# Hybrid mLSTM and short-convolution step: GpSimd sums of weight blocks in two half-width operations

**Trace summary.** How to read it: one execution, slowest core, us unless ns; L and a number is a source line. 1 busy time by engine, 2 the same in 40 slices (tenths; PEclk the granted TensorE clock), 3 DMA queues, 4 the chain that set the end, 5 groups by cost and what they waited for, 6 DMA issues and landing times. The chain is left out here.

```text
span 2311.9 us, 41617 instructions
## 1 busy us (share of the span) xinstructions
PE 2266.1 (98%) x14531; PEld 2193.5 (95%) x14531; DVE 1692.4 (73%) x2947; ACT 1057.7 (46%) x1961; POOL 167.3 (7%) x140
## 2 busy tenths in 40 slices
PE   8999999999999999999999999999999999999998
PEld 8998999999999999999999999999999999999776
DVE  4337799999877577777768577777776857766766
ACT  4224454343445455455656445455555524323432
POOL 0011122112101000000002000100000000011000
PEclk9999999999999999999999999999999999999999
DMA  6674788677866666555684666575576767769552
GB/s 228 207 224 142 236 259 254 213 223 234 273 214 196 201 207 204 184 166 186 187 259 156 215 208 204 179 220 164 187 229 187 217 184 235 211 152 254 148 182 92
DMA packets 477630, 469.35 MB, mean 203 GB/s; under 512 B 36282, under 2 KB 390714, under 8 KB 477494
## 3 DMA queue, kind: packets, MB, share of 16 engines
q1 hardware_dynamic: 466230, 446.50, 61.8%
q0 software_dynamic: 4352, 8.46, 2.3%
q10 hardware_dynamic: 6912, 12.59, 1.6%
HBM read 319.48 MB, written 148.01 MB: 202 GB/s over the span
## 5 line engine op out<-in xcount | busy, mean ns | idle before, releaser
L1906 PE MATMUL b_g<-x_hi,w_hi 128*128 128x344 f32 (+1 forms) x3024 | 987.2, 326 | 20.2 <-DVE part L1568 7.3
L1906 PE MATMUL b_g<-x_lo,w_hi 128*128 128x344 f32 (+1 forms) x3024 | 967.2, 320 | 0.0
L1906 PE MATMUL b_g<-x_hi,w_lo 128*128 128x344 f32 (+1 forms) x3024 | 966.0, 319 | 0.0
L1906 PEld LDWEIGHTS b_g<-x_hi,w_hi 128*128 128x128 f32 x3024 | 568.8, 188 | 33.8 <-DVE part L1568 7.9
L1906 PEld LDWEIGHTS b_g<-x_lo,w_hi 128*128 128x128 f32 x3024 | 568.8, 188 | 1.7
L1906 PEld LDWEIGHTS b_g<-x_hi,w_lo 128*128 128x128 f32 x3024 | 568.8, 188 | 0.0
L1377 ACT ACTIVATE w_hi<-w_operands 128x512 fp32r<-128x512 f32 x519 | 323.1, 628 | 313.6 <-PE b_g L1906 273.0
L1534 DVE TENSOR_TENSOR w_lo<-w_operands,w_hi 128x512 fp32r<-128x512 f32 x519 | 374.1, 733 | 8.5 <-ACT w_hi L1377 7.3
L2491 PE MATMUL c_g<-act_hi_a,proj_ops 128*128 128x258 f32 x1024 | 186.9, 283 | 1.7 <-PEq L989 1.7
L1377 ACT ACTIVATE w_hi<-stages 128x512 fp32r<-128x512 f32 x216 | 132.9, 627 | 116.3 <-PE b_g L1906 87.1
L2491 PEld LDWEIGHTS c_g<-act_hi_a,proj_ops 128*128 128x128 f32 x1024 | 158.7, 189 | 2.0 <-DVE proj_ops L257 2.0
(11 more groups left out here) (315 smaller groups left out, 3020.3 us busy)
## 6 DMA issues: line engine op xcount, KB each, us to landing
w_operands<-w_in SPq DMA_DIRECT2D x282, 256.0 KB, 5.2
stages<-w_ops_d SPq DMA_DIRECT2D x36, 768.0 KB, 5.0
w_operands<-w_ops_d SPq DMA_DIRECT2D x34, 768.0 KB, 4.9
stages<-w_in SPq DMA_DIRECT2D x72, 256.0 KB, 4.0
w_operands<-w_ops_d SPq DMA_DIRECT2D x70, 256.0 KB, 6.4
w_ops_d<-w_operands SPq DMA_DIRECT2D x18, 768.0 KB, 4.0
w_ops_d<-stages SPq DMA_DIRECT2D x18, 768.0 KB, 3.5
proj_whole<-sums_d SPq DMA_DIRECT2D x46, 256.0 KB, 6.6
```

Source lines behind the costliest of these rows:

```text
L1906: last = nc.tensor.matmul(bank[:, 0:n], w[:, j, k, :], x[:, k, 0:n], start=(j < 4 and k == 0 and m == 0), stop=(k == 3 and m == 2), skip_g ...
```

**Starting point.**

| | us |
|---|---|
| median of 3 runs (lowest, highest) | 2316.66 (2312.45, 2317.73) |
| profiled execution, its own time | 2313.64 |
| profiled execution, span of the core | 2311.9 |
| TensorE busy | 2266.1 (98%) |
| VectorE busy | 1692.4 (73%) |
| ScalarE busy | 1057.7 (46%) |
| GpSimd busy | 167.3 (7%) |

**Reference program.**

```python
def layer(x, C0, n0, m0, conv0, norm_w, w_in, b_i, b_f, head_norm_w, conv_w, w_proj_m, w_proj_c, w_out):
    xn = rmsnorm(x, norm_w)
    proj = xn @ w_in
    q, k, v, i_pre, f_pre, o_pre, z_m, b_g, c_g, x_c, z_c, g_m, g_c = jnp.split(proj, offs, axis=-1)
    ...
    h, C1, n1, m1 = mlstm_chunkwise(q, k, v, ig, lf, C0.astype(f32), n0.astype(f32), m0.astype(f32))
    h = h * lax.rsqrt(jnp.mean(h * h, axis=-1, keepdims=True) + EPS)
    h = (h.reshape(B, L, D_M) * head_norm_w.astype(f32)).astype(x.dtype)
    h = h * jax.nn.sigmoid(o_pre) * jax.nn.silu(z_m)
    y_m = h @ w_proj_m
    cv, conv1 = short_conv(c_g * x_c, conv0, conv_w)
    y_c = (jax.nn.silu(z_c) * b_g * cv) @ w_proj_c
    mix = jax.nn.sigmoid(g_m) * y_m + jax.nn.sigmoid(g_c) * y_c
    out = x + mix @ w_out
    return out, C1, n1, m1, conv1
```

**Change tried.** Each of the four sums of a block, one operation on 128 partitions by 4x128 columns, is made as two operations on 2x128 columns. Only the second of the two increments the semaphore, so its counts and all waits are as they were.

```diff
             def projection_sum(b, at):
 
                 r0, r1, r2, r3, t = raw_pieces
+
+                def halves(out, x, y, op):
+                    for k in (0, 2):
+                        last = nc.gpsimd.tensor_tensor(out[:, k:k + 2], x[:, k:k + 2], y[:, k:k + 2], op)
+                    last.then_inc(q_set, 1)
+
                 if at == 0:
                     pool.wait_ge(q_in, 64 * (b + 1))
-                    nc.gpsimd.tensor_tensor(t, r1, r3, ALU.add).then_inc(q_set, 1)
+                    halves(t, r1, r3, ALU.add)
                 elif at == 1:
                     pool.wait_ge(q_set, 4 * b + 1)
-                    nc.gpsimd.tensor_tensor(r3, t, r0, ALU.subtract).then_inc(q_set, 1)
+                    halves(r3, t, r0, ALU.subtract)
                 elif at == 2:
-                    nc.gpsimd.tensor_tensor(r1, r0, r1, ALU.subtract).then_inc(q_set, 1)
+                    halves(r1, r0, r1, ALU.subtract)
                 else:
                     pool.wait_ge(q_set, 4 * b + 2)
-                    nc.gpsimd.tensor_tensor(r2, r2, r3, ALU.subtract).then_inc(q_set, 1)
+                    halves(r2, r2, r3, ALU.subtract)
```

**Effect.** The kernel needs nearly the same time, 0.4% more.

| | before | after |
|---|---|---|
| median of 15 runs each, us (lowest, highest) | 2316.26 (2312.45, 2322.92) | 2325.5 (2319.66, 2332.4) |
| ratio, 95% interval | | 1.004 (1.0032 to 1.0048) |
| profiled execution, its own time, us | 2313.64 | 2332.4 |

The kernel became 9.2 us slower. Of the 18.6 us between the spans, 4.3 us are there before the first sum starts (264.90 against 269.16 us) and do not belong to the change. From the first block's start to the last's it is 598.40 - 264.90 = 333.5 us before and 613.13 - 269.16 = 344.0 us after: 10.5 us over eleven distances between blocks, near the difference of the medians. The other 3.8 us come behind the last block's start.

What follows compares the result with a forecast made beforehand. Between 250 and 620 us the kernel was taken as bound by TensorE, busy 364.3 of 370 us. Nothing was counted on the path: 2316.7 + 0 = 2316.7 us, range 2311 to 2323.

Steps and rivals of the forecast that it cites:

- The step that failed: At TensorE, 250 to 620 us: evictions are some products ahead and no wait shows, so 0 us counted on the path.
- The hold of ScalarE: At ScalarE's store of the sums, issued 0.03 us behind the last sum: ScalarE is held by GpSimd there.
- slide of 1 to 3 us: ScalarE's next work behind its store of the sums was to start 1 to 3 us later.
- The term counted as 0: Delay reaching TensorE from the longer sums in the twelve weight blocks: 0 us added to 2316.7 us.
- The size of the block's growth: On GpSimd, four more operation starts of about 0.2 us: 0.8 us a block, about 10 us over twelve blocks.
- The looser statement of 7 to 10 us a block: GpSimd's block of sums beside VectorE was expected to take some 7 to 10 us instead of 7.
- VectorE's loss: VectorE taking turns with GpSimd on SBUF: shorter but more numerous turns, total loss about equal.
- The rival named in advance: ScalarE and VectorE clear PSUM banks too late; 1 us a block reaching TensorE gives 2328 us; chance of slower 0.12.

**Why the prediction was wrong.**

Forecast: no change, 2316.7 us with a range of 2311 to 2323 and 0.78 for "the same". Measured: 2325.5 against 2316.26 us, ratio 1.004 (1.0032 to 1.0048).

**Main cause.** The block of four sums became longer, 6.22 to 8.39 us in the mean of twelve, and ScalarE waits for its end in the middle of its own program, ahead of the stores it issues. Its next work (the high part of a weight operand, the evictions, the activations) starts about 1 us later in the third of the twelve blocks, whose timeline was followed; VectorE's operations that need it move by as much, and TensorE finds a PSUM bank not yet read. Its waits for evictions between 250 and 640 us rise from 6.4 to 14.5 us, by 8.1 us, near the 9.2 us of the medians. Runs from both sides show it. With whole sums and one small GpSimd operation of 2.7 us put ahead of the signal that ScalarE waits for, beside which VectorE ran undisturbed in all twelve blocks, the kernel took 2336.27 against 2315.15 us, with TensorE waiting at the same evictions. With the halves kept and the stores issued by GpSimd, so that ScalarE waits for no sums, it took 2307.87 against 2314.63 us; the same move of the stores with whole sums changed nothing (2314.67 us).

**The step that failed** was "TensorE has evictions some products ahead and shows no wait at this place, so I count nothing on the path". The hold of ScalarE had been found, and its slide of 1 to 3 us had been estimated about right; that it would be absorbed was taken from the absence of a wait. In the kernel before, in the third block, TensorE's product started 0.09 us behind the end of the eviction it needs. No wait was recorded, and no slack was left either: 1.0 us of delay at ScalarE was 1.0 us at VectorE's eviction and at the product. The term counted as 0 was 9.2 / 12 = 0.77 us a block.

**The size of the block's growth.** The prediction put 0.8 us on a block for eight starts in place of four, from undisturbed operations; it was 2.17 us. Undisturbed, a half takes 0.73 and a whole 1.29 us, so two halves cost 0.17 us more. Beside VectorE a half takes about 1.17 and a whole about 1.74 us, and two halves cost 0.6 us more: either is some 0.45 us longer than undisturbed, as if each operation paid its own turn behind VectorE. The looser statement of 7 to 10 us a block held.

**VectorE's loss was not equal but smaller.** The prediction had VectorE lose about as much beside halves. In the third block two of its operations on weights took 3.06 us together beside whole sums and 2.21 us beside halves, and the next one 1.78 against 1.22 us; over the whole trace its busy time fell from 1692.4 to 1684.7 us. This is a gain, and it was hidden under the hold: with the stores issued by GpSimd, halves took 2307.87 us and whole sums 2314.67 us. So the change has two effects: shorter turns beside VectorE that give back 3 to 7 us (6.8 us of the medians, of which some 3.5 us go with a higher granted clock), and a hold that costs 12 to 16 us by estimate (the 9.2 us and this gain, if the two simply add). The run with the small operation fits that: whole sums held 2.6 us longer lost 21 us, with no shorter turns to give anything back.

**The rival named in advance** was the right mechanism: ScalarE and VectorE, held longer, clear the banks too late, at a price of 12 us for 1 us a block. It was given a chance of 0.12.

The Trainium skill, page "SBUF — State Buffer", section "Who interferes with whom", says that a VectorE instruction with two SBUF inputs contends with a GpSimd instruction that reads SBUF, and that one with at most one SBUF input, outside the 2-port modes, does not. The Trainium skill, same page, section "SBUF: two separate sides", says that of two such instructions the one that starts first holds the ports for its whole length and the other fully blocks. The traces agree on the sums: a VectorE operation with two SBUF inputs took 1.78 us beside a whole sum and 1.22 us beside halves where it takes 0.68 us undisturbed, and an eviction with one input in PSUM took 0.50 us in the middle of a sum. They disagree on the small power operation, which reads two SBUF inputs: during its 2.73 us VectorE's operations were not blocked (0.68 and 0.69 us), so there the measurement decides.

**What to carry to other kernels.**

An engine that waits on a semaphore only to issue a DMA is on the path of everything behind that issue in its program; before the work in front of that semaphore is made longer, follow what the engine does next until it reaches the bottleneck. "No wait recorded" is not slack: compare the end of the producer with the start of the consumer. Shorter GpSimd operations were kinder to VectorE here (1.22 for 1.78 us) and longer in total (8.39 for 6.22 us a block); which of the two counts depends on who waits for the total.

**What the runs showed of the hardware.**

- Beside a VectorE that works on SBUF operands, splitting a GpSimd operation costs 0.6 us (two times 1.17 against 1.74 us), undisturbed only 0.17 us (two times 0.73 against 1.29 us).
- A GpSimd power operation on 128x12 elements took 2.73 us in most blocks, and VectorE's 128x512 operations that started beside it ran at 0.68 to 0.69 us in all twelve blocks, not held up by it.
- Four stores issued by GpSimd took 2.2 us in the third block (0.56 + 0.54 + 1.13), far less than the estimate of 4 x 1.2 us from this kernel's other GpSimd stores, and began 0.7 us behind the last sum. In some blocks the last of the four came later: in the second it started 4.2 us behind the end of the third.
